# Three edits to one kernel: the first projection chunks in halves of 256 columns, the first loads on other queues and asked for earlier, and the last product of VectorE behind the last residuals

## The chip, the cores and the metric

The kernel runs on the eight NeuronCores of one Trainium2 chip, one program on every core, with no traffic between the cores. The metric is the device time of the slowest core in microseconds (us). Each core computes one of the eight prompt sequences (2048 tokens of 1024 values) and 16 of the 128 sample sequences (4 tokens each, 64 rows).

## What is computed

The reference, cut to what matters:

```python
h = x * rsqrt(mean(x * x, -1) + EPS) * norm_g           # RMSNorm, 1024 wide
proj = h @ w_in                                          # 1024 -> 3072
b_g, c_g, u, z_a, v, z_b = split(proj)                   # six parts of 512
y_a = b_g * conv3(c_g * u) * silu(z_a)                   # causal, 3 taps
pooled = windowed_mean(v, (2, 4, 8, 16)) - v             # 4 groups of 128
y_b = (pooled @ pool_w[group]) * pool_scale * silu(z_b)
y = rmsnorm(x + concat(y_a, y_b) @ w_out, final_g)
```

The tails of `c_g * u` and of `v` are returned as new states.

## The kernel before

**Tiling.** The 2048 tokens are cut into four blocks of 512 (b = 0 to 3), each of four row tiles gs of 128 tokens; the sample rows are tile 16, computed within block 0. A row tile is loaded as 128 x 1024 f32 into one of eight buffers `xt`. ScalarE squares it with a sum (`square`), GpSimd makes the reciprocal root (`rstd`), VectorE multiplies by it and by the spread gain row `gb` into a bf16 tile `xsb` (`normalise`, and for tiles 0 to 3 `first_normalise`, in two halves of 512). The tile is then turned so that the 1024 model values lie on the partitions: for tiles 0 to 3 and 16 by TensorE (`first_transposes`, `transposes`) into PSUM, from where ScalarE takes the first half and VectorE the second into `hT[0]` (`first_evacuate` on both engines); for all others by a transposing DMA on SyncE's queue (`flip`).

**Projection.** One chunk is 128 of the 3072 output columns for a block: eight matmuls, one for each 128 of the model dimension, with a 128 x 128 piece of `w_in` as weights and up to 512 tokens as the moving side. Block 0 begins with the four `v` chunks (g = 3, 2, 1, 0; `project_first(g, lo, hi)` computes the token columns lo to hi), then come the `zb` chunks with those of the sample rows, then for each j the chunks u, c, za, b. Each chunk's bank of PSUM is emptied by ScalarE (v, zb, u, za) or VectorE (c, b). The output product (`out_matmul`) of a block follows its last chunk, then comes the next block.

**What sets the order.** Every engine's instructions are written out by hand, in the order in which they stand in the block of that engine, and semaphores count each kind of step. An engine does not pass a wait, so what stands behind one waits too. ScalarE's order at the start is `square` of tiles 0, 1, 2, `first_evacuate` of 0, 1, 2, `square` 3, `first_evacuate` 3, `square` 16, and then the four `take_v`. A `zb` chunk needs the bank of the `v` chunk four places earlier, so `project(0, "zb", 3)` waits for `take_v(0, 3)`.

**Loads.** SyncE's queue asks for x0 to x3 and the constants. ScalarE's asks for the gain row alone, and at the end stores half a tile. GpSimd's queue asks for everything else: `w_piece(k)` brings a piece of `w_in` with a cast from f32 to bf16 (pieces 0 to 3 are the `v` columns of g = 3, 2, 1, 0; 4 to 7 the `zb` columns; 8 to 13 the others), then w_out, x4 to x7, the final gain. The first of these waits in program order for x0's landing (`pool.wait_ge(m_x[0], 16)`), and `rstd` of tiles 0 to 3 stands between the pieces.

**TensorE's start.** `keep_busy(n)` is n matmuls on zeros whose result nobody reads, so that the engine is at work before its data is there. `spread_gain(i)` multiplies a column of ones by the gain row into PSUM, and VectorE copies it into `gb`, in two halves.

**The end.** The last tile, 15, has three output units: 512 columns (h = 0) and two of 256 (h = 1, 2). VectorE adds each to the tile (`residual`), `times_fg_last` multiplies the first half by the final gain, `out_norm(14)` finishes tile 14 (its store is on SyncE's queue), `square_last` and `rstd` give tile 15's root, `scale_last` on ScalarE finishes its first half and `out_norm_last` on VectorE its second.

## Time and profile before

| what | us |
|---|---|
| median of three runs | 259.11 (258.97 to 260.12) |
| the profiled execution's own time | 259.01 |
| its span, slowest core (core 7) | 257.5 |
| spans of cores 0 to 7 | 257.0, 256.9, 257.1, 256.4, 256.9, 257.4, 257.1, 257.5 |
| TensorE busy in the span | 246.2 (96%) |
| VectorE, ScalarE, GpSimd busy | 158.0, 94.9, 91.4 |
| share of TensorE in the chain that ended last | 90% |
| share of DMA in that chain | 6% |

The span goes from the first instruction of the program to the last on one core; the execution's time is 1.5 us longer. All times of rows below are from the start of the span. A time such as 16.60 is when an instruction starts.

### The profile page before, as it was taken

The numbers are of one execution on the slowest core, as the hardware profiler recorded it, in microseconds if no ns is written. First come the engines' busy times: TensorE is split into PE (matmuls) and PEld (weight loads), VectorE is DVE, ScalarE is ACT, GpSimd is POOL, SyncE is SP. The second block draws the span as 40 slices with busy tenths as digits, with TensorE's granted clock in tenths as the row PEclk, the third lists the DMA queues.
The fourth block names the chain that finished last, engine by engine and source line by source line (L and its number), as shares of the span: only waits on it lengthen the run. The fifth ranks groups of instructions, "written<-read, shape, count | busy, mean of one in ns | idle before, by whom it ended". The sixth has DMA issues, their size and how long they took to land.

```text
span 257.5 us, 4313 instructions; the slowest of 8 cores (256.4 to 257.5 us)
## 1 busy us (share of the span) xinstructions
PE 246.2 (96%) x1346; PEld 115.6 (45%) x1346; DVE 158.0 (61%) x264; ACT 94.9 (37%) x181; POOL 91.4 (35%) x121
## 2 busy tenths in 40 slices
PE   6979999999999999999999999999999999999990
PEld 2336555555444444444444444444444444444450
DVE  1753308778879555968676327867776106776473
ACT  2535423232436555332234463423133322222142
POOL 1856996017114679210012785000014860000021
PEclk9999999999999999999999999999999999999996
DMA  6999999999998599600136950201034200000034
GB/s 139 230 165 172 167 164 209 167 164 244 179 262 181 138 330 258 92 11 14 28 53 227 274 181 1 45 0 42 4 122 163 86 3 0 0 0 3 0 145 182
DMA packets 22920, 31.19 MB, mean 121 GB/s; under 512 B 15361, under 2 KB 16145, under 8 KB 22386
## 3 DMA queue, kind: packets, MB, share of 16 engines
q1 hardware_dynamic: 19280, 18.50, 26.2%
q0 software_dynamic: 3472, 12.16, 25.7%
q8 instruction: 11, 0.18, 0.3%
q10 hardware_dynamic: 146, 0.27, 0.3%
q14 instruction: 11, 0.09, 0.2%
HBM read 27.05 MB, written 9.24 MB: 141 GB/s over the span
## 4 chain that ended last, share of the span: by engine, by line
PE 90%; DMA 6%; issue 1%; DVE 0%; ACT 0%; POOLq 0%; ACTq 0%; DVEq 0%
PE pP L452 64%; PE pO L506 11%; PE pP L506 10%; DMA w_in_bf<-w_in 4%; PE pP L428 3%; DMA xt<-xp 2%; PE pW L462 1%; PE pO L501 1%; DVE xt L854 0%; POOLq L119 0%; DVE xt L843 0%; ACT v_ext_s L641 0%; PE pT L407 0%; ACT junk L606 0%; PE pO L398 0%
## 5 line engine op out<-in xcount | busy, mean ns | idle before, releaser
L452 PE MATMUL pP<-hT,w_in_bf 128*128 128x512 bf16 x736 | 164.4, 379 | 0.0
L452 PEld LDWEIGHTS pP<-hT,w_in_bf 128*128 128x128 bf16 x736 | 70.9, 98 | 83.3 <-issue 0.4
L594 ACT ACTIVATE junk<-xt 128x1025 bf16<-128x1025 f32 (+1 forms) x32 | 33.9, 1060 | 53.4 <-DVE xt L843 37.1
L987 POOL TENSOR_TENSOR rh<-ssh,neghalf 128x1 f32<-128x1 f32 x16 | 9.7, 608 | 98.8 <-ACT junk L594 97.4
L805 DVE TENSOR_TENSOR cu_ext<-pP,cu_ext 128x512 f32<-128x512 f32 x16 | 11.1, 691 | 38.2 <-PE pP L452 38.2
L506 PE MATMUL pO<-w_out_bf,mix 128*128 128x512 bf16 (+1 forms) x136 | 30.1, 373 | 0.0
L506 PE MATMUL pP<-w_out_bf,mix 128*128 128x512 bf16 (+1 forms) x128 | 28.1, 372 | 0.0
L686 ACT ACTIVATE A<-cu_ext,consts_sb 128x512 f32<-128x512 f32 x16 | 11.6, 722 | 35.9 <-DVE cu_ext L805 33.5
L755 DVE SCALAR_TENSOR_TENSOR xsb<-xt,rx,gb 128x1024 bf16<-128x1024 f32 (+1 forms) x13 | 18.6, 1434 | 7.6 <-POOL rx L987 7.6
L987 POOL TENSOR_TENSOR rx<-ssx,neghalf 128x1 f32<-128x1 f32 (+1 forms) x17 | 10.7, 629 | 34.8 <-ACT junk L594 34.7
L662 ACT ACTIVATE cu_ext<-pP 128x512 f32<-128x512 f32 x16 | 9.6, 597 | 36.3 <-PE pP L452 29.4
L873 DVE SCALAR_TENSOR_TENSOR xt<-xt,rh,fgb 128x1024 f32<-128x1024 f32 x15 | 20.6, 1376 | 1.9 <-POOL rh L987 1.9
L506 PEld LDWEIGHTS pO<-w_out_bf,mix 128*128 128x128 bf16 x136 | 13.2, 98 | 14.7
L1027 POOL TENSOR_TENSOR s2buf<-v_ext 128x526 f32<-128x526 f32 (+3 forms) x16 | 18.7, 1166 | 2.6 <-ACT v_ext L641 1.5
L1027 POOL TENSOR_TENSOR s4buf<-s2buf 128x524 f32<-128x524 f32 (+5 forms) x15 | 18.4, 1224 | 2.1
L506 PEld LDWEIGHTS pP<-w_out_bf,mix 128*128 128x128 bf16 x128 | 12.5, 98 | 14.4
L843 DVE TENSOR_TENSOR xt<-pO,xt 128x512 f32<-128x512 f32 (+1 forms) x17 | 11.1, 670 | 7.7 <-PE pO L506 7.7
L653 ACT ACTIVATE sbz<-pP 128x512 f32<-128x512 f32 x16 | 9.5, 594 | 13.1 <-PE pP L452 12.8
L819 DVE SCALAR_TENSOR_TENSOR A<-cu_ext,consts_sb,A 128x512 f32<-128x512 f32 x16 | 12.4, 773 | 2.0 <-DVE A L816 0.5
L843 DVE TENSOR_TENSOR xt<-pP,xt 128x512 f32<-128x512 f32 (+1 forms) x16 | 10.6, 670 | 4.8 <-PE pP L506 4.8
L816 DVE SCALAR_TENSOR_TENSOR A<-cu_ext,consts_sb,A 128x512 f32<-128x512 f32 x16 | 12.9, 804 | 1.1 <-ACT A L686 0.9
L776 DVE SCALAR_TENSOR_TENSOR pooled<-s16buf,v_ext 128x512 bf16<-128x512 f32 x4 | 2.8, 692 | 15.8 <-POOL s16buf L1027 15.8
(104 smaller groups left out, 200.6 us busy)
## 6 DMA issues: line engine op xcount, KB each, us to landing
yp<-xt SPq DMA_DIRECT2D x15, 512.0 KB, 3.5
xt<-xp SPq DMA_DIRECT2D x12, 512.0 KB, 6.4
w_in_bf<-w_in POOLq DMA_DIRECT2D x8, 256.0 KB, 10.4
w_in_bf<-w_in POOLq DMA_DIRECT2D x4, 512.0 KB, 16.9
w_in_bf<-w_in POOLq DMA_DIRECT2D x2, 1024.0 KB, 15.7
w_out_bf<-w_out POOLq DMA_DIRECT2D x2, 1024.0 KB, 27.8
xt<-xp POOLq DMA_DIRECT2D x4, 512.0 KB, 30.2
fgb<-fg POOLq DMA_DIRECT2D x1, 512.0 KB, 36.0
```

Source lines behind the costliest of these rows:

```text
L452: ins = t.matmul(bank[:, 0:n], lhsT=w_in[:, off + kc * width:off + kc * width + 128], rhs=hT_of(b)[:, kc, 0:n], start=(kc == 0), stop=(kc ...
L506: ins = t.matmul(out_bank(gs, h)[0:m, 0:n], lhsT=mix_of(b)[:, kc, c0:c0 + m], rhs=w_out[:, side, kc, lo:lo + n], start=(i == 0), stop=(i = ...
L594: t.activation(out=junk[0:m, 0:D + 1], in_=with_eps(gs), func=AF.Square, scale=1.0 / ROOT_D, accum_out=dst[0:m, gs:gs + 1]).then_inc(a_sq. ...
L686: t.activation(out=A_of(b, j), in_=cu(b, j, 0, ntok(b)), func=AF.Copy, scale=cw[:, 3 * j:3 * j + 1]).then_inc(a_t1.up((b, j)), 1)
L755: t.scalar_tensor_tensor(out=xsb(gs)[0:m, :], in0=xtile(gs)[0:m, :], scalar=rx[0:m, gs:gs + 1], in1=gb[0:m, :], op0=ALU.mult, op1=ALU.mult ...
L805: t.tensor_tensor(out=cu_new(b, j), in0=bank_of(c), in1=cu_new(b, j), op=ALU.mult).then_inc(d_ch.up(c), 1)
L816: t.scalar_tensor_tensor(out=A, in0=cu(b, j, u, u + n), scalar=cw[:, 3 * j + 1:3 * j + 2], in1=A, op0=ALU.mult, op1=ALU.add).then_inc(d_ow ...
L819: t.scalar_tensor_tensor(out=A, in0=cu(b, j, 2 * u, 2 * u + n), scalar=cw[:, 3 * j + 2:3 * j + 3], in1=A, op0=ALU.mult, op1=ALU.add).then_ ...
L843: t.tensor_tensor(out=x, in0=out_bank(gs, h)[0:m, 0:cs.stop - cs.start], in1=x, op=ALU.add).then_inc(d_th.up((gs, h)), 1)
L873: t.scalar_tensor_tensor(out=xtile(gs)[0:m, :], in0=xtile(gs)[0:m, :], scalar=rh[0:m, gs:gs + 1], in1=fgb[0:m, :], op0=ALU.mult, op1=ALU.m ...
L987: t.tensor_tensor(out=dst[0:m, gs:gs + 1], in0=src[0:m, gs:gs + 1], in1=neghalf[0:m, :], op=ALU.pow).then_inc(done.up(gs), 1)
L1027: ins = t.tensor_tensor(out=wsb[ww][:, lo:hi], in0=in0, in1=in1, op=ALU.add)
```

## The change

- TensorE: the first `v` chunks of g = 3, 2, 1 are computed in two parts of 256 columns instead of 384 and 128. The part (g = 3, columns 0 to 256) stands before the transposes of tile 2, the parts of g = 2 and g = 1 between these and the transposes of tile 3, and then come the three second parts. The gain spread stands behind two idle matmuls instead of five, and the idle matmuls after it are dealt out anew.
- ScalarE: its queue asks for x1 and x3, which leave SyncE's. `square` 3 stands before `first_evacuate(2)`.
- VectorE: `first_normalise` waits for each half of the gain by itself. `first_evacuate(1)` stands before `first_normalise(2)`. At the end `residual(15, 1)` and `residual(15, 2)` stand before `times_fg_last`.
- GpSimd: pieces 0 and 1 are asked for before the identity matrix is made, with no wait for x0; pieces 2 and 3 each move up past one `rstd`.

```diff
--- before.py
+++ after.py
@@ -520,22 +520,21 @@
                 for gs, h in UNITS[b][:2]:
                     out_matmul(b, gs, h, 7)
 
-            keep_busy(5)
+            keep_busy(2)
             spread_gain(0)
             spread_gain(1)
+            keep_busy(3)
+            first_transposes(0)
             keep_busy(4)
-            first_transposes(0)
-            keep_busy(3)
             first_transposes(1)
-            keep_busy(4)
+            keep_busy(2)
+            project_first(3, 0, 256)
             first_transposes(2)
-            keep_busy(2)
-            project_first(3, 0, 384)
-            project_first(2, 0, 384)
+            project_first(2, 0, 256)
+            project_first(1, 0, 256)
             first_transposes(3)
-            project_first(1, 0, 384)
             for g in (3, 2, 1):
-                project_first(g, 384, 512)
+                project_first(g, 256, 512)
             project_first(0, 0, 512)
             project(0, "zb", 3)
             project(0, "zb", 2)
@@ -687,6 +686,8 @@
                              scale=cw[:, 3 * j:3 * j + 1]).then_inc(a_t1.up((b, j)), 1)
 
             t.dma_start(out=gain_row, in_=ng_d).then_inc(m_g, 16)
+            for gs in (1, 3):
+                t.dma_start(out=xt[gs][:, :], in_=xp[gs * 128:(gs + 1) * 128, :]).then_inc(m_x[gs], 16)
             act.wait_ge(p_id.sem, p_id.n("neghalf"))
             t.activation(out=junk[:, 0:1], in_=neghalf[:, 0:1], func=AF.Silu).then_inc(a_sq.up("warm"), 1)
             square("x", 0)
@@ -694,8 +695,8 @@
             square("x", 2)
             first_evacuate(0)
             first_evacuate(1)
+            square("x", 3)
             first_evacuate(2)
-            square("x", 3)
             first_evacuate(3)
             square("x", 16)
             for g in GS_DOWN:
@@ -757,8 +758,8 @@
 
             def first_normalise(gs):
                 dve.wait_ge(p_rx.sem, p_rx.n(gs))
-                dve.wait_ge(d_g.sem, d_g.n(1))
                 for h in range(2):
+                    dve.wait_ge(d_g.sem, d_g.n(h))
                     cs = slice(h * 512, (h + 1) * 512)
                     t.scalar_tensor_tensor(out=xsb(gs)[:, cs], in0=xt[gs][:, cs], scalar=rx[:, gs:gs + 1],
                                            in1=gb[:, cs], op0=ALU.mult,
@@ -889,8 +890,8 @@
             first_normalise(0)
             first_normalise(1)
             first_evacuate(0)
+            first_evacuate(1)
             first_normalise(2)
-            first_evacuate(1)
             first_evacuate(2)
             first_normalise(3)
             first_evacuate(3)
@@ -951,10 +952,10 @@
                 if b < 3:
                     out_norm(4 * b + 3)
             residual(15, 0)
+            residual(15, 1)
+            residual(15, 2)
             dve.wait_ge(d_th.sem, d_th.n((15, 0)))
             times_fg_last()
-            residual(15, 1)
-            residual(15, 2)
             out_norm(14)
             out_norm_last()
 
@@ -1030,18 +1031,17 @@
             t.memset(neghalf[:], -0.5).then_inc(p_id.up("neghalf"), 1)
             t.memset(half[:], 0.5).then_inc(p_id.up("half"), 1)
             t.memset(ones[:], 1.0).then_inc(p_id.up("ones"), 1)
+            w_piece(0)
+            w_piece(1)
             t.memset(ident_bf[:], 0.0).then_inc(p_own.up(), 1)
             pool.wait_ge(p_own.sem, p_own.n)
             t.affine_select(out=ident_bf[:], in_=ident_bf[:], compare_op=ALU.not_equal, fill=1.0, base=0,
                             pattern=[[-1, 128]], channel_multiplier=1).then_inc(p_id.up("bf"), 1)
             pool.wait_ge(p_id.sem, p_id.n("half"))
-            pool.wait_ge(m_x[0], 16)
-            w_piece(0)
-            w_piece(1)
+            w_piece(2)
             rstd("x", 0)
-            w_piece(2)
+            w_piece(3)
             rstd("x", 1)
-            w_piece(3)
             t.dma_start(out=xt_s[0:64, :], in_=xs_d[:, :]).then_inc(m_xs, 16)
             w_piece(4)
             rstd("x", 2)
@@ -1129,8 +1129,8 @@
                     t.dma_start(out=ss_other[64 * side:64 * side + 64, :],
                                 in_=ssh[64 - 64 * side:128 - 64 * side, 16:17]).then_inc(m_swap, 16)
 
-            for gs in range(4):
-                load_x(gs)
+            load_x(0)
+            load_x(2)
             t.dma_start(out=consts[:], in_=const_d).then_inc(m_const, 16)
             for gs in range(4, 8):
                 flip(gs)
```

TensorE, first rows of its program up to the first `zb` chunk; `pooled` are the idle matmuls, `ones_row` the gain spread, `ident_bf` the transposes, L428 the first `v` chunks:

```order
@@ -1,20 +1,19 @@
 L373 UNCONDITIONAL_BRANCH
-L387 MATMUL pP<-pooled 128x512 x5
+L387 MATMUL pP<-pooled 128x512 x2
 L380 MATMUL pP<-hT,ones_row 128x512 x2
-L387 MATMUL pP<-pooled 128x512 x4
+L387 MATMUL pP<-pooled 128x512 x3
```

The gain spread moves up past three idle matmuls. Further down on the same engine, from the transposes of tile 1 on (pW and pO):

```order
 L398 MATMUL pW<-ident_bf,xsb 128x128 x4
 L398 MATMUL pO<-ident_bf,xsb 128x128 x4
-L387 MATMUL pP<-pooled 128x512 x4
+L387 MATMUL pP<-pooled 128x512 x2
+L428 MATMUL pP<-hT,w_in_bf 128x256 x8
 L398 MATMUL pT<-ident_bf,xsb 128x128 x4
 L398 MATMUL pO<-ident_bf,xsb 128x128 x4
-L387 MATMUL pP<-pooled 128x512 x2
-L428 MATMUL pP<-hT,w_in_bf 128x384 x16
+L428 MATMUL pP<-hT,w_in_bf 128x256 x16
 L398 MATMUL pW<-ident_bf,xsb 128x128 x4
 L398 MATMUL pO<-ident_bf,xsb 128x128 x4
-L428 MATMUL pP<-hT,w_in_bf 128x384 x8
-L428 MATMUL pP<-hT,w_in_bf 128x128 x24
+L428 MATMUL pP<-hT,w_in_bf 128x256 x24
 L428 MATMUL pP<-hT,w_in_bf 128x512 x8
 L452 MATMUL pP<-hT,w_in_bf 128x512 x16
```

Behind the transposes of tile 3 (the second pW and pO pair) stood eight matmuls that need tiles 0 to 2 alone; now the first matmul behind them needs tile 3. VectorE at the end of its program, before the change:

```order
217 L843 TENSOR_TENSOR xt<-pP,xt 128x512
218 L847 TENSOR_TENSOR s8buf<-xt,fgb 128x512
219 L843 TENSOR_TENSOR xt<-pP,xt 128x256
220 L843 TENSOR_TENSOR xt<-pO,xt 128x256
221 L873 SCALAR_TENSOR_TENSOR xt<-xt,rh,fgb 128x1024
222 L854 SCALAR_TENSOR_TENSOR xt<-xt,rh,fgb 128x512
```

and after it:

```order
217 L844 TENSOR_TENSOR xt<-pP,xt 128x512
218 L844 TENSOR_TENSOR xt<-pP,xt 128x256
219 L844 TENSOR_TENSOR xt<-pO,xt 128x256
220 L848 TENSOR_TENSOR s8buf<-xt,fgb 128x512
221 L874 SCALAR_TENSOR_TENSOR xt<-xt,rh,fgb 128x1024
222 L855 SCALAR_TENSOR_TENSOR xt<-xt,rh,fgb 128x512
```

The product with the final gain (s8buf) moves behind the two residuals of 256 columns, and `out_norm(14)` (128x1024) still follows.

## Rows read from the trace of the kernel before

**Rows 1.** Chain of waits, core 7: start us, us, what.

```profile
6.61 9.85 DMA w_in_bf<-w_in
...
16.60 2.76 PE pP L428 x16
...
24.32 3.45 PE pP L452 x16
...
82.15 15.65 PE pP L452 x72
```

**Rows 2.** Timeline, core 7, 11 to 23 us: start us, us, engine line operation, idle before.

```profile
11.17 1.06 ACT L594 ACTIVATE junk<-xt 128x1025 bf16<-128x1025 f32 x1 [1.42 <-DMA xt<-xp]
...
12.70 0.59 ACT L620 ACTIVATE hT<-pW 128x512 bf16<-128x512 bf16 x1
...
19.79 4.53 PE L428 MATMUL pP<-hT,w_in_bf 128*128 128x384 bf16 x40
19.91 0.42 DVE L769 COPY hT<-pO 128x512 bf16<-128x512 bf16 x1 [1.53 <-PE pO L398]
...
22.09 1.06 ACT L594 ACTIVATE junk<-xt 64x1025 bf16<-64x1025 f32 x1 [1.82 <-DMA xt<-xs]
```

**Rows 3.** Timeline of core 1, TensorE.

```profile
15.71 2.76 PE L428 MATMUL pP<-hT,w_in_bf 128*128 128x384 bf16 x16 [0.40 <-DVE hT L769]
...
23.36 3.62 PE L452 MATMUL pP<-hT,w_in_bf 128*128 128x512 bf16 x16
```

**Rows 4.** DMA issues, core 7: x3 at 2.46, w_piece(0) at 6.61, w_piece(2) at 8.43; last figure us to landing.

```profile
xt<-xp SPq DMA_DIRECT2D x1, 512.0 KB, 9.8
w_in_bf<-w_in POOLq DMA_DIRECT2D x1, 256.0 KB, 9.9
w_in_bf<-w_in POOLq DMA_DIRECT2D x1, 256.0 KB, 11.2
```

**Rows 5.** Core 1: GpSimd's timeline at 4.94 us, and w_piece(0)'s landing.

```profile
4.94 1.30 POOL L968 DMA_DIRECT2D w_in_bf<-w_in  x2 [2.99 <-DMA xt<-xp]
...
w_in_bf<-w_in POOLq DMA_DIRECT2D x1, 256.0 KB, 9.5
```

**Rows 6.** DMA queues (packets, MB, share): core 7, 2.4 to 10.5 us; core 1, 5.7 to 9.7.

```profile
q1 hardware_dynamic: 504, 1.88, 98.0%
...
q1 hardware_dynamic: 311, 1.08, 97.0%
```

**Rows 7.** Stretches, core 7: busy (x) of PE, PEld, DVE, ACT, POOL; PEclk, DMA share, GB/s.

```profile
6.00:6.50 0.50, 0.50 (x2) 0.33 (x1) 0.08 (x1) 0.31 (x1) 0.00 (x0) 1.00 0.18 74
...
8.70:9.20 0.50, 0.50 (x3) 0.15 (x1) 0.40 (x2) 0.50 (x1) 0.30 (x1) 1.00 0.18 41
...
42.00:78.00 36.00, 36.00 (x261) 17.94 (x258) 28.45 (x63) 11.87 (x28) 9.19 (x16) 1.00 1.02 199
```

**Rows 8.** Core 7, 75 to 79 us, timeline; the last flip's landing; core 5, TensorE.

```profile
75.67 1.06 ACT L594 ACTIVATE junk<-xt 128x1025 bf16<-128x1025 f32 x1 [0.59 <-DMA xt<-xp]
...
77.74 1.28 DVE L755 SCALAR_TENSOR_TENSOR xsb<-xt,rx,gb 128x1024 bf16<-128x1024 f32 x1
...
hT<-xsb SPq DMA_TRANSPOSE x1, 2.8
...
82.09 2.10 PE L452 MATMUL pP<-hT,w_in_bf 128*128 128x512 bf16 x9
```

**Rows 9.** Timeline, core 7, the end.

```profile
250.20 0.69 DVE L847 TENSOR_TENSOR s8buf<-xt,fgb 128x512 f32<-128x512 f32 x1 [0.46 <-DVE xt L843]
...
251.14 0.41 DVE L843 TENSOR_TENSOR xt<-pO,xt 128x256 f32<-128x256 f32 x1
251.47 1.27 DVE L873 SCALAR_TENSOR_TENSOR xt<-xt,rh,fgb 128x1024 f32<-128x1024 f32 x1
...
254.17 0.33 SPq L1173 DMA_DIRECT2D yp<-xt  x1
```

**Rows 10.** DMA, core 7, 253.4 to 256.6 us: all packets.

```profile
DMA packets 432, 1.05 MB, mean 328 GB/s; under 512 B 48, under 2 KB 48, under 8 KB 432
```

## The prediction

> **What bounds the kernel now.** The chain of waits, read first, is TensorE nearly from end to end: it starts at 16.60 us with the first `v` matmuls, reaches the first `zb` chunk at 24.3 and the second block at 82.1 without a pause that counts [rows 1]. A change before 16.6 us shortens the kernel only if that whole stream starts earlier and nothing later in block 0 stops it again. So there are three things to read: what opens the stream, what could stop it, and what follows its end.
>
> What opens it differs by core. On core 7 it is the landing of `w_piece(0)`, asked for at 6.61 and 9.9 us under way [rows 1, 4]. On core 1, as on the others, it is tile 2's evacuation by VectorE, at 15.71, and the piece had landed at 4.94 + 9.5 = 14.4 [rows 3, 5].
>
> What could stop it, by queues. x0 to x3 and the constants are all asked for by 3.3 us. On core 7 the hardware queue passes 504 packets from 2.4 to 10.5 us, and GpSimd's queue none, though its pieces were asked for from 6.61 on; core 1 asked at 4.94 and still shows none up to 9.7 [rows 4 to 6]. Asking 1.7 us earlier did not bring the weights earlier. They were served behind the x tiles. From then on the DMA engines are full: a share of 1.02 from 42 to 78 us [rows 7]. That stream ends with x4 to x7, and x7 decides the second block: it lands at 75.67, is normalised from 77.74 to 79.02, its flip takes 2.8 us, and lands at 81.9, against a second block that begins at 82.1 on core 7 and 82.09 on core 5 [rows 1, 8]. **This is a second gate, 0.2 us behind the first.** Only two stretches of the early stream are nearly empty, 6.0 to 6.5 and 8.7 to 9.2, each with a share of 0.18 [rows 7].
>
> **The change part by part.**
>
> *TensorE's order.* The matmuls stay the same in columns: 16384, in 24.3 - 16.6 - 0.4 (transposes of tile 3) = 7.3 us, so 0.9 us for 8 x 256. Two things are added behind the start T0. The transposes of tile 2 now lie within the stream: 0.4 us. And the cover over tile 3's evacuation is gone: before, the matmuls at 19.79 ran on while VectorE copied until 20.33 [rows 2]; now the next matmul needs that copy, so TensorE stands still for 20.33 - 19.79 = 0.55 us. The first `v` chunks end at T0 + 7.3 + 0.4 + 0.4 + 0.55 = T0 + 8.7, where it was T0 + 7.7. So T0 must come 1.0 us earlier to gain nothing: 15.6 on core 7, 14.7 on core 1.
>
> *T0.* It needs tiles 0 and 1 evacuated and piece 0. ScalarE's order did not change there: `square` of tile 2 stands ahead of both evacuations, so x2's landing decides. Before, the square began at 11.17 and the evacuation of tile 1 ended at 13.3 [rows 2]. The spread of the gain and its waits by halves bring tile 0 forward by up to a microsecond, but that is hidden by this square; I cost them at nothing, and if x2 did come sooner they would be worth having. x2 now shares the engines with x3 instead of going ahead of it. It lands between 11.1 as now and x3's 2.46 + 9.8 = 12.3 [rows 4]; from there the square (1.06 and the read of its sum, 1.25), two evacuations of 0.6: T0 between 13.3 and 14.7. I take 14.2, nearer the later end, because two loads that share end together.
>
> *The early pieces.* Their landing is what no row shows. Above: as before, 14.4 for piece 0 on core 1, and on core 7 16.5, with piece 2 at 8.43 + 11.2 = 19.6 [rows 4, 5]. Below: asked for 5.3 us earlier, they land 5.3 us earlier. TensorE wants piece 2 at T0 + 0.9 + 0.4 + 0.9 = 16.4. With piece 2 in time the chunks end at 14.2 + 8.7 = 22.9; at 19.6 on core 7 they end at 19.7 + 0.9 + 0.4 + 0.55 + 4.5 = 26.1. I take 17.4, between them, because the pieces are now queued with the x tiles and not behind them: 17.4 + 6.4 = 23.8, 0.5 before the 24.3 of core 7 and 0.4 after the 23.36 of core 1.
>
> *Tile 3.* `square` 3 before `first_evacuate(2)`, and on VectorE the evacuation of tile 1 before the normalising of tile 2, shorten chains that end before the transposes of tile 3 are reached. Nothing.
>
> *What a gain meets.* `take_v(0, 3)` stands behind the square of the sample tile, at 22.09, which waits for xs [rows 2]. xs keeps its place in the queue, so `zb` begins no sooner than about 23.7. Then the second gate: at 82.09 on core 5 the flip has just landed. So what is gained at the start counts by at most 0.1 to 0.4 us, unless the DMA stream as a whole moves. It can: with two hardware queues and GpSimd's filled from the outset the two empty stretches may close, 1.0 us at most, 0 at least. I take 0.3. **Sum for TensorE: -0.3 us.**
>
> *The end.* `times_fg_last` started at 250.20 and took 0.69, and the last residual ended at 251.55 behind it; without it that residual ends at about 251.2, 0.35 earlier, and with it the square, the root and ScalarE's store. But `out_norm(14)`, begun at 251.47 for 1.27 us, now follows the product at 251.9 and ends at 253.15 instead of 252.74; then `out_norm_last` ends 0.2 earlier than before, so SyncE's last store leaves at 254.0 instead of 254.17 [rows 9]. Tile 14's 512 KB store leaves 0.4 later, and it stands ahead of the other two on engines that move 1.05 MB in 3.2 us [rows 10]. If the chain binds, -0.2; if the engines do, +0.4. I take +0.1.
>
> **Sum:** 259.01 (the profiled execution) - 0.3 + 0.1 = 258.8. The execution lies 0.1 under the median of 259.11; I leave that.
>
> **The rivals.**
>
> *Sharing delays the x tiles (slower).* The mechanism: every queue gets its turn, and seven loads asked for by 3.5 us share what four had. Seven times 128 packets at 504 in 8.1 us [rows 6] are 14.4 us; x2, x3, x0, x1 and two pieces are through after 768, at 14.7, and x2 lands 1.8 later, as x3 does now, at 16.5. Tile 3's chain (ScalarE's square behind tile 1's evacuation, 16.5 + 1.25 + 1.2 + 1.25, root 0.75, normalising 1.4, transposes and copy 0.9) ends at 23.3, the chunks at 27.8. If GpSimd's queue joins only 4.2 us after it is asked, as its first packets do now (after 10.5 for 6.61), x2 lands near 13 and the chunks end at 24.1. The middle, 26.0, is 1.8 more than now, and 260.9 in all. It decides from an x2 that lands after about 13.5. Against it: a waiting queue took nothing from the one ahead [rows 5, 6]. The Trainium skill (DMA: Bandwidth & Descriptors, Queues, rings and completion order) says that each DMA engine takes its queues in turn, a packet from each. By that rule this rival would be the likeliest; the rows of before do not agree, with no packet of GpSimd's in 3.9 us beside a queue that was a fifth full for a while.
>
> *The pieces don't come sooner (no change of the loads).* If GpSimd's packets start when the x tiles are through whatever is asked, pieces land as now. A core like core 1 then ends its chunks at 24.4 instead of 23.4, at the level of core 7 now, and core 7's own case costs up to 1.8. The slowest core begins the second block 0.3 later: 259.4. For it: two cores with different asking times and the same landing. It is also how the change would not do what it says.
>
> *The stream moves by all of both empty stretches (faster).* Pieces and x tiles early, x7 1.0 us earlier, the second block at 81.0, with the end at +0 to -0.2: 257.8. For it: the two stretches are there with loads waiting; against it: nothing shows what made them, and x2 and xs must come earlier too.
>
> **How the numbers follow.** Forecast 0.50, its own range 258.1 to 259.6; no sooner pieces 0.20 (259.4, up to 260.9 if core 7's case recurs); full stream 0.17 (257.2 to 258.1); sharing 0.13 (259.3 to 262.4). A measurement of this kernel tells about 0.5%, 1.3 us, from no change: faster is under 257.8, slower over 260.4. Faster: 0.13 of the full stream's 0.17 and 0.03 of the forecast's, 0.16. Slower: 0.08 of sharing and 0.02 of the late pieces, 0.10. Same: 0.74. Range 257.4 to 260.5, which leaves 0.1 out at either side.
>
> **What would show it.** Right: a first `v` matmul near 14.2, a still stretch of about 0.55 us behind the transposes of tile 3, `zb` from about 23.8, the last flip of the first four within 0.4 us of the second block's start, and tile 14's store 0.4 us later. GpSimd's first packets before 6 us, with x2 after 13.5, would show the sharing; first packets after 10 the late pieces; x7 landed before 74.7 the full stream. The forecast is wrong if the second block begins outside 81.4 to 82.4 on the slowest core, or if the end behind the last matmul changes by over 0.4.

## The result and the profile after

| | median us | runs |
|---|---|---|
| kernel before, measured beside it | 259.28 | 258.74 to 260.46, six |
| changed kernel | 262.58 | 262.24 to 262.91, six |
| ratio | 1.0106 | 1.0077 to 1.0134 |

The change makes the kernel slower by 1.1%, 2.8 us by the ratio (the two medians differ by 3.3 us, which the interval includes); the prediction said 258.8, and at most 260.5. The profiled execution took 262.44, 3.43 more than that of before. The slowest core is now core 4, with a span of 260.9.

The chain of waits, core 4 (start us, us, what), answers to [rows 1]:

```profile
1.63 9.87 DMA xt<-xp
...
16.61 1.79 PE pP L428 x8
19.26 2.34 PE pP L428 x16
22.76 4.51 PE pP L428 x32
27.27 3.45 PE pP L452 x16
...
85.21 15.65 PE pP L452 x72
```

The chain used to go through a weight piece. Now it goes through the load of an x tile, asked for at 1.63 and landed 9.87 us later, at 11.5: x1, the first of the two that ScalarE's queue now asks for. TensorE's stream starts where it did, at 16.6, not 2.4 us sooner. But `zb` begins at 27.1, not at 24.3, and the second block at 85.2, not at 82.1. From there to the end nothing changed but the tail.

The timeline of core 4 from 9 to 27 us answers to [rows 2] and [rows 3]:

```profile
9.43 1.36 PE L387 MATMUL pP<-pooled 128*128 128x512 bf16 x4
...
11.64 1.06 ACT L593 ACTIVATE junk<-xt 128x1025 bf16<-128x1025 f32 x1 [5.67 <-DMA xt<-xp]
...
12.94 0.56 POOL L988 TENSOR_TENSOR rx<-ssx,neghalf 128x1 f32<-128x1 f32 x1 [5.71 <-ACT junk L593]
...
13.61 1.41 DVE L764 SCALAR_TENSOR_TENSOR xsb<-xt,rx,gb 128x512 bf16<-128x512 f32 x2 [4.71 <-POOL rx L988]
...
14.51 0.58 PE L398 MATMUL pW<-ident_bf,xsb 128*128 128x128 bf16 x4 [3.72 <-DVE xsb L764]
...
16.54 1.87 PE L428 MATMUL pP<-hT,w_in_bf 128*128 128x256 bf16 x8
...
18.20 0.63 PE L398 MATMUL pT<-ident_bf,xsb 128*128 128x128 bf16 x4
...
19.05 2.55 PE L428 MATMUL pP<-hT,w_in_bf 128*128 128x256 bf16 x16
...
22.15 0.42 DVE L770 COPY hT<-pO 128x512 bf16<-128x512 bf16 x1 [1.04 <-PE pO L398]
...
22.76 4.51 PE L428 MATMUL pP<-hT,w_in_bf 128*128 128x256 bf16 x32 [0.72 <-DVE hT L770]
```

Read the brackets downwards: one late load stops four engines in turn. ScalarE has waited 5.67 us for x1, GpSimd for ScalarE's square, VectorE for the root, and TensorE 3.72 us for the normalised tile. Then read the durations. Eight matmuls of 256 columns stand at 1.87 us, where [rows 3] had sixteen of 384 in 2.76: 0.91 us per 1000 columns against 0.45. The granted clock, the column behind the five busy times, says why. Stretches of core 4 (columns as in [rows 7]):

```profile
8.40:10.80 2.40, 2.31 (x12) 1.11 (x12) 0.50 (x1) 0.00 (x0) 0.00 (x0) 1.00 1.02 215
10.80:14.50 3.70, 0.00 (x0) 0.02 (x1) 0.89 (x2) 2.77 (x5) 1.56 (x3) 0.87 1.06 208
14.50:16.50 2.00, 1.91 (x10) 0.88 (x10) 1.50 (x4) 1.33 (x3) 1.48 (x3) 0.50 1.10 166
...
18.40:21.50 3.10, 3.10 (x27) 2.61 (x25) 1.75 (x3) 0.60 (x1) 3.10 (x7) 0.69 1.05 174
21.50:27.10 5.60, 4.88 (x41) 3.52 (x40) 2.63 (x3) 3.42 (x6) 3.79 (x5) 1.00 1.08 162
```

TensorE did nothing from 10.8 to 14.5 (busy 0.00 of 3.70). In that stretch its clock fell from 2.4 to 1.2 GHz, and it stayed at 0.50 until well into the first `v` chunks. That column has to be read with the durations. The trace records the clock from its first rise on, which was at 10.1 us on core 4, and what lies before that is printed as 1.00, though three idle matmuls at 6.71 took 1.46 us, the pace of the lower level. On cores 1, 5 and 7 of the changed kernel the first rise comes only at 19.1 to 20.6 us: there the clock did not fall in the stop, it had not risen before it. Core 1:

```profile
9.86 1.91 PE L387 MATMUL pP<-pooled 128*128 128x512 bf16 x4
14.35 0.59 PE L398 MATMUL pW<-ident_bf,xsb 128*128 128x128 bf16 x4 [2.58 <-DVE xsb L764]
16.38 1.87 PE L428 MATMUL pP<-hT,w_in_bf 128*128 128x256 bf16 x8
```

In the kernel before, the first rise was at 11.0 to 14.2 us on all eight cores and no fall followed it before the last microseconds.

Where the packets went, core 4 (queue, packets, MB, share of the 16 engines), first 4 to 7 us, then 7 to 10.5, then 10.5 to 14.5, answers to [rows 6]:

```profile
q10 hardware_dynamic: 45, 0.18, 54.3%
q1 hardware_dynamic: 65, 0.26, 42.8%
...
q0 software_dynamic: 88, 0.18, 45.1%
q10 hardware_dynamic: 121, 0.44, 33.1%
q1 hardware_dynamic: 116, 0.21, 18.4%
...
q0 software_dynamic: 211, 0.37, 70.3%
q10 hardware_dynamic: 120, 0.42, 29.2%
q1 hardware_dynamic: 86, 0.04, 5.2%
```

q1 is SyncE's queue (x0, x2, constants), q10 ScalarE's (x1, x3), q0 GpSimd's (the weights). From 7 us on, GpSimd's queue moves packets beside the two others. Before, no packet of it was seen up to 10.5 [rows 6], but there the window of [rows 6] ends. The same core from 10.5 to 12.2 us, just before x3 landed at 12.3:

```profile
q0 software_dynamic: 58, 0.12, 59.2%
q1 hardware_dynamic: 213, 0.28, 50.8%
```

So the weights shared with x3 already in the kernel before. On its eight cores 62 to 89 of GpSimd's packets began before x3 had landed; in the changed kernel 322 to 420 did.

The end, core 4, answers to [rows 9]:

```profile
254.14 0.68 DVE L848 TENSOR_TENSOR s8buf<-xt,fgb 128x512 f32<-128x512 f32 x1
...
254.74 1.28 DVE L874 SCALAR_TENSOR_TENSOR xt<-xt,rh,fgb 128x1024 f32<-128x1024 f32 x1
...
255.38 1.04 POOL L988 TENSOR_TENSOR rh<-ssh,neghalf 128x1 f32<-128x1 f32 x1 [1.01 <-ACT junk L605]
...
257.42 0.33 SPq L1173 DMA_DIRECT2D yp<-xt  x1
```

From the start of the last matmul to the end of the span it is now 7.12 to 7.51 us on the eight cores; before, 6.92 to 7.22. So of the 3.43 us, 3.06 lie before the second block (85.15 on core 4 against the 82.09 of [rows 8], which core 7 has to 0.01) and 0.37 in the tail (7.48 on core 4 against 7.11 on core 7 before).

### The profile page after: what moved, and what is told of

It is laid out like the page before. It is cut to its first block, busy times and chain, and to the rows that moved or that the text cites. A ratio compares the mean times of both kernels' runs of the same rounds, so it can differ in the third digit from the quotient of the medians.

```text
span 260.9 us, 4299 instructions; the slowest of 8 cores (259.0 to 260.9 us)
## 1 busy us (share of the span) xinstructions
PE 246.6 (95%) x1339; PEld 117.3 (45%) x1339; DVE 157.2 (60%) x264; ACT 95.7 (37%) x181; POOL 91.5 (35%) x121
## 4 chain that ended last, share of the span: by engine, by line
PE 90%; DMA 4%; DVE 1%; issue 1%; ACT 1%; POOL 0%; POOLq 0%; ACTq 0%; DVEq 0%
PE pP L452 63%; PE pO L506 11%; PE pP L506 9%; DMA xt<-xp 4%; PE pP L428 3%; PE pW L462 1%; PE pO L501 1%; PE pO L398 0%; POOLq L119 0%; DVE xt L874 0%; PE pP L387 0%; PE pW L398 0%; DVE xsb L764 0%; DVE xt L844 0%; DVE xt L855 0%
## 5 line engine op out<-in xcount | busy, mean ns | idle before, releaser
L685 ACT ACTIVATE A<-cu_ext,consts_sb 128x512 f32<-128x512 f32 x16 | 11.5, 722 | 35.8 <-DVE cu_ext L806 33.5
L988 POOL TENSOR_TENSOR rx<-ssx,neghalf 128x1 f32<-128x1 f32 (+1 forms) x17 | 11.7, 687 | 36.4 <-ACT junk L593 36.4
L874 DVE SCALAR_TENSOR_TENSOR xt<-xt,rh,fgb 128x1024 f32<-128x1024 f32 x15 | 20.6, 1376 | 1.9 <-POOL rh L988 1.9
L1028 POOL TENSOR_TENSOR s2buf<-v_ext 128x526 f32<-128x526 f32 (+3 forms) x16 | 18.0, 1126 | 3.4 <-ACT v_ext L640 2.3
L506 PEld LDWEIGHTS pP<-w_out_bf,mix 128*128 128x128 bf16 x128 | 12.5, 98 | 14.5
L652 ACT ACTIVATE sbz<-pP 128x512 f32<-128x512 f32 x16 | 9.5, 596 | 14.2 <-PE pP L452 14.0
L640 ACT ACTIVATE v_ext<-pP 128x512 f32<-128x512 f32 x16 | 9.5, 595 | 12.1 <-PE pP L452 10.1
L844 DVE TENSOR_TENSOR xt<-pP,xt 128x512 f32<-128x512 f32 (+1 forms) x16 | 10.6, 669 | 5.0 <-PE pP L506 4.8
L820 DVE SCALAR_TENSOR_TENSOR A<-cu_ext,consts_sb,A 128x512 f32<-128x512 f32 x16 | 12.4, 774 | 1.7
L817 DVE SCALAR_TENSOR_TENSOR A<-cu_ext,consts_sb,A 128x512 f32<-128x512 f32 x16 | 12.1, 756 | 1.1 <-ACT A L685 0.9
## 6 DMA issues: line engine op xcount, KB each, us to landing
xt<-xp ACTq DMA_DIRECT2D x2, 512.0 KB, 11.4
```

What stands on the lines that cost most here:

```text
L506: ins = t.matmul(out_bank(gs, h)[0:m, 0:n], lhsT=mix_of(b)[:, kc, c0:c0 + m], rhs=w_out[:, side, kc, lo:lo + n], start=(i == 0), stop=(i = ...
L685: t.activation(out=A_of(b, j), in_=cu(b, j, 0, ntok(b)), func=AF.Copy, scale=cw[:, 3 * j:3 * j + 1]).then_inc(a_t1.up((b, j)), 1)
L817: t.scalar_tensor_tensor(out=A, in0=cu(b, j, u, u + n), scalar=cw[:, 3 * j + 1:3 * j + 2], in1=A, op0=ALU.mult, op1=ALU.add).then_inc(d_ow ...
L820: t.scalar_tensor_tensor(out=A, in0=cu(b, j, 2 * u, 2 * u + n), scalar=cw[:, 3 * j + 2:3 * j + 3], in1=A, op0=ALU.mult, op1=ALU.add).then_ ...
L844: t.tensor_tensor(out=x, in0=out_bank(gs, h)[0:m, 0:cs.stop - cs.start], in1=x, op=ALU.add).then_inc(d_th.up((gs, h)), 1)
L874: t.scalar_tensor_tensor(out=xtile(gs)[0:m, :], in0=xtile(gs)[0:m, :], scalar=rh[0:m, gs:gs + 1], in1=fgb[0:m, :], op0=ALU.mult, op1=ALU.m ...
```

## The experiments

Three questions. Which of the four edits makes it slower? Is the late start a matter of shared DMA engines? How much is TensorE's clock? Each ratio is against the kernel before, run on the same chip; in brackets its 95% interval.

**e1: the loads as before, all else of the change.**

```diff
-            w_piece(0)
-            w_piece(1)
             t.memset(ident_bf[:], 0.0)
 ...
+            pool.wait_ge(m_x[0], 16)
+            w_piece(0)
+            w_piece(1)
```

```diff
-            for gs in (1, 3):
-                t.dma_start(out=xt[gs][:, :], in_=xp[gs * 128:(gs + 1) * 128, :])
 ...
-            load_x(0)
-            load_x(2)
+            for gs in range(4):
+                load_x(gs)
```

> The change with all loads asked for as before (x1 and x3 on SyncE's queue, the first weights behind x0), the rest of the change kept. Theory A, the loads are the cause: x1 lands by 9.5 us again, TensorE's wait for it shrinks under 2 us, its clock does not fall, the first zb chunk begins at 23.0 to 24.6 and the time is 258.6 to 259.8. Theory B, the order of the first chunks (the lost cover over tile 3's evacuation and the second set of transposes in the stream) is the cause: the first zb chunk stays at 26 or later and the time at 261.5 or more.

1.0046 [1.0025 to 1.0067]. x1 lands at 6.7 to 9.0 again. The first `v` matmul comes at 14.0 to 15.9 over the eight cores, near where the prediction had wanted it, and still the kernel is slower than before. On all eight it waits there for piece 0, for 0.72 to 2.81 us, and on three of them the first 8 x 256 columns then take 1.84 to 1.86 us. Over half of the loss is the loads; the rest is in what e1 keeps: TensorE's order, the fewer idle matmuls and the new end.

**e2: only the early weights of the two load edits; x1 and x3 stay with SyncE.** All else as in the change; its edit is the second half of e1's.

> The change with x1 and x3 back on SyncE's queue, weights still asked for at once. If the second hardware queue is what delays x1 (its first packets came 2.8 us after the ask): x1 lands at 7 to 9.5, x3 at 13 to 14, first zb chunk 24 to 24.8, time 259.3 to 260.3. If the early weights delay x1: it still lands at 11, and the time stays above 261.5.

1.0115 [1.0062 to 1.0167]. x1 lands at 6.3 to 8.6, but x2 at 13.1 to 14.1 and x3 at 16.1 to 18.9. The early weights delay whatever tile stands behind x1 in the same queue; ScalarE's queue only chose which one that is.

**e3: only x1 and x3 on ScalarE's queue; the weights as before.** All else as in the change; its edit is the first half of e1's.

> The change with the weights asked for behind x0 as before, x1 and x3 still on ScalarE's queue. If the second hardware queue is the cause: x1 still lands at 10 to 11.5, the clock still falls, time 261 to 262.6. If the early weights are the cause: x1 lands by 9 and the time is under 260.

1.0038 [1.0015 to 1.0061]: the same as e1. x1 lands at 9.3 to 10.8 here, later than in e1, but as the first `v` matmul has to wait for piece 0 in e1, a later x1 is hidden: it comes at 14.2 to 15.8 here. Beside the new order the split costs nothing more. The early weights are the difference to 1.0106, 0.68% or 1.8 us.

**e7: the kernel before, with nothing but the early weights** (pieces 0 to 2, and the wait for x0 gone).

```diff
+            w_piece(0)
+            w_piece(1)
             t.memset(ident_bf[:], 0.0)
 ...
-            pool.wait_ge(m_x[0], 16)
-            w_piece(0)
-            w_piece(1)
+            w_piece(2)
             rstd("x", 0)
-            w_piece(2)
+            w_piece(3)
             rstd("x", 1)
-            w_piece(3)
```

> The kernel before with one edit, pieces 0, 1 and 2 asked for at once. If the queues take turns: x2 lands at 13 to 14 instead of 10 to 11 and x3 at 16 to 18; the first v matmuls, which need tile 2 here, begin at 17.5 to 18.5 instead of 15.2 to 16.6, and the time is 1.3 to 2.5 above before. If the early asking only hurts with the new order of chunks, it is within 0.5 of before.

1.0108 [1.0083 to 1.0133]: as much as the whole change loses, by this one edit. (The losses of the edits do not add up: e7's 1.08% and e1's 0.46% are more than 1.06%.) Core 5, first the packets from 5 to 8 us, then its timeline:

```profile
q1 hardware_dynamic: 130, 0.45, 56.2%
q0 software_dynamic: 64, 0.13, 41.1%
...
14.32 1.06 ACT L594 ACTIVATE junk<-xt 128x1025 bf16<-128x1025 f32 x1 [4.92 <-DMA xt<-xp]
...
17.18 0.58 PE L398 MATMUL pT<-ident_bf,xsb 128*128 128x128 bf16 x4 [2.81 <-DVE xsb L763]
```

Where the x tiles had the engines to themselves, GpSimd's queue now has 41% of them. x2's square begins at 14.32 (11.17 in [rows 2]), TensorE stands still for 2.81 us behind it, and the granted clock of this core is 0.50 from 18 to 20 us. Piece 0 lands at 10.6 to 12.9, over 3 us sooner than before. Nobody waits for it there.

**e8: the kernel before, with nothing but the split onto ScalarE's queue.**

```diff
+            for gs in (1, 3):
+                t.dma_start(out=xt[gs][:, :], in_=xp[gs * 128:(gs + 1) * 128, :])
 ...
-            for gs in range(4):
-                load_x(gs)
+            load_x(0)
+            load_x(2)
```

> The kernel before with one edit, x1 and x3 on ScalarE's queue. If the second hardware queue neither moves more nor costs: x1 lands at 9 to 10 instead of 7 to 9.4, x2 and x3 as before, and as tile 2 opens the stream the time is within 0.3 of before. If it fills the empty stretches of the early DMA stream: x3 lands before 11 and the time is 0.3 to 0.6 under before.

1.0033 [1.0019 to 1.0048]. x1 lands at 9.1 to 10.3, where it had 7.0 to 9.4, and x2 at 8.7 to 10.1, where it had 9.4 to 11.2. Tile 1's chain is late, and the first `v` matmul comes at 16.1 to 17.9. Two loads that share end together: that x2 gains is what the prediction wanted, but x1 pays for it, and x1's square stands ahead of x2's on ScalarE.

**e15: piece 0 alone ahead of the wait for x0** (on e12, below).

```diff
+            w_piece(0)
             pool.wait_ge(m_x[0], 16)
-            w_piece(0)
             w_piece(1)
```

> e12 with piece 0 alone asked for before the wait for x0. If each piece asked for early takes its turns from the x tiles, 128 packets of it are in front of x2: x2 lands about 1 us later than in e12 and piece 0 by 13, the first v matmul begins within 0.5 us of e12's, and the ratio is 0.998 to 1.002. If only the three together delay x2 (a full queue), x2 keeps its time and the ratio is 0.996 to 0.998.

1.0050 [1.0026 to 1.0075], where e12 without it has 0.9978 on another chip, and e14, on the same chip, 1.0002. Neither expectation quite holds: x2 lands at 9.1 to 12.2, so it is delayed on some cores only, but x3 at 12.8 to 15.1 on all of them (10.9 to 12.3 in e12). The slowest core begins the second block some 0.5 us later. Part of that is an edit that e12 had taken over: `square` 3 stands ahead of `first_evacuate(2)`, so that ScalarE now holds tile 2 back while it waits for x3. On five cores the first `v` matmul waits 0.7 to 1.4 us for that evacuation, as on core 5:

```profile
15.21 1.06 ACT L594 ACTIVATE junk<-xt 128x1025 bf16<-128x1025 f32 x1 [1.15 <-DMA xt<-xp]
16.27 0.58 ACT L620 ACTIVATE hT<-pT 128x512 bf16<-128x512 bf16 x1
17.20 1.46 PE L428 MATMUL pP<-hT,w_in_bf 128*128 128x384 bf16 x8 [0.92 <-ACT hT L620]
```

So one early piece is dear already, in this order of squares; what it costs with the squares as before was not run.

**e4 and e11: the clock.** e4 is the change with 14 idle matmuls, not 4, between the transposes of tiles 0 and 1, which is where TensorE stood still. e11 does the same to e7, with 16 for 4 behind tile 1.

```diff
             first_transposes(0)
-            keep_busy(4)
+            keep_busy(14)
             first_transposes(1)
```

> The change with 14 idle matmuls instead of 4 between the transposes of tiles 0 and 1, so that TensorE has work while x1 is on its way. If the clock's fall to half between 13.4 and 20.5 us is a term of its own: the granted clock stays at 1.00, the part of 8 x 256 columns takes 0.9 instead of 1.87 us, and the time falls by 1.2 to 2.0, to 260.6 to 261.4. If x1 and the weights alone set the end of the first chunks, it changes by under 0.4.

> The kernel before with early weights (1.0108), with 16 idle matmuls instead of 4 behind tile 1's transposes, so that the clock does not fall while TensorE waits for x2. If the loss has two parts, late x2 and the clock: the granted clock stays at 1.00, the time is 1.004 to 1.008. If late x2 alone makes it, it stays at 1.010 or above.

e4: 1.0063 [1.0034 to 1.0091]; e11: 1.0071 [1.0045 to 1.0097]. TensorE of core 4 in e4:

```profile
9.38 4.56 PE L387 MATMUL pP<-pooled 128*128 128x512 bf16 x14
15.23 0.38 PE L398 MATMUL pW<-ident_bf,xsb 128*128 128x128 bf16 x4 [1.29 <-DVE xsb L764]
...
17.06 1.03 PE L428 MATMUL pP<-hT,w_in_bf 128*128 128x256 bf16 x8 [0.35 <-DVE hT L770]
```

The tiles are as late as in the change, and the matmul behind them begins no sooner (17.06 here, 16.54 there). But eight of them take 1.03 us, not 1.87, and so they do on all eight cores. Work that is of no use and adds nothing to the output wins back 1.1 us in the one pair and 1.0 in the other. Each is a difference of two ratios, uncertain by about 1.0 us; the durations in the traces are the firmer evidence. In e11 the 0.7% that is left is the late x tile itself; in e4 the 0.6% holds the cost of the order too.

**e9, e10, e6: three tries at the order's own cost.** e9 is e1 with 14 idle matmuls, e10 is e9 with `project_first(1, 0, 256)` put behind the transposes of tile 3, and e6 is that last edit on e3:

```diff
-            project_first(1, 0, 256)
             first_transposes(3)
+            project_first(1, 0, 256)
```

> The run with loads as before and the new order (1.0046), with 14 idle matmuls instead of 4 between the transposes of tiles 0 and 1. If the late rise of TensorE's clock is most of what the new order costs: the first 8 x 256 columns take 0.9 to 1.0 instead of up to 1.87 us and the time falls to 1.000 to 1.002 of before. If the wait for piece 2 and the lost cover are most of it, it stays at 1.003 or above.

> As the run before this in the list, and the first half of chunk 1 behind the transposes of tile 3. With the clock up, the cover shows: the stop behind tile 3's transposes is gone, 0.3 to 0.7 us under that run. If the first chunks end by piece 2's landing (about 18) plus what follows it, nothing changes between the two.

> As the run with late weights and x1, x3 on ScalarE's queue (1.0038), with the first half of chunk 1 (eight matmuls of 256 columns) moved behind the transposes of tile 3, so that these matmuls cover its evacuation. If the lost cover is a term: the stop of 0.72 us behind the transposes of tile 3 is gone, piece 2 is waited for later, and the time falls by 0.5 to 1.0, to the level of before or 0.2 under. If the end of the first chunks hangs on the pieces alone, it stays.

e9: 1.0057 [1.0037 to 1.0078], e10: 1.0066 [1.0045 to 1.0087], e6: 1.0044 [1.0021 to 1.0067], against 1.0046 and 1.0038 of their bases. None gains. In e9 the first 8 x 256 columns take 1.03 us on every core, and the time stays over 1.003: so the low clock is not most of what e1 loses. How large a part it is, e9 does not tell, since its idle matmuls cost something themselves. Where TensorE's clock had not risen yet, the fourteen ran at the lower pace. On cores 0, 5 and 6 they lasted to between 15.4 and 16.0 and held the first `v` matmul back themselves, to 16.6 to 17.3. In e10 and e6 the stop behind tile 3's transposes goes, and on several cores one of 0.42 to 0.46 comes ahead of them. They left the order's cost open. It took e13 and e14.

**e5 and e12: the small edits.** e5 is the kernel before with the waits for the gain by halves, `square` 3 and VectorE's evacuation of tile 1 moved, and the new end. e12 is e5 with the old end:

```diff
+            dve.wait_ge(d_th.sem, d_th.n((15, 0)))
+            times_fg_last()
             residual(15, 1)
             residual(15, 2)
-            dve.wait_ge(d_th.sem, d_th.n((15, 0)))
-            times_fg_last()
```

> Loads and TensorE's order as before; left of the change are the gain's waits by halves, square 3 and tile 1's evacuation moved up, and the two last residuals ahead of the product. Theory: these cost nothing, the end adds 0 to 0.2, and the time is within 0.3 of before. If one of them carries a part of the loss, it is 0.5 or more above.

> The small edits alone (1.0005), with the end of VectorE's program as before. That run began the second block by 81.6 on every core, 0.5 under before's latest, and had 7.4 to 7.6 us behind the last matmul's start, where before had 6.9 to 7.2. If the later store of tile 14 makes those 0.4 us: 6.9 to 7.2 again and a time of 0.998 to 0.9995. If it is that all cores store at once there: it stays at 7.4 or more and the time at 1.000.

e5: 1.0005 [0.9987 to 1.0024]; e12: 0.9978 [0.9960 to 0.9997]. From the last matmul's start to the end it is 7.39 to 7.57 us in e5 and 6.65 to 7.12 in e12. So the new end costs some 0.6 us against e12. e12 is the one version of fifteen that beats the kernel before, by 0.2%, with an interval that nearly touches no change, and e14 below, which holds the same edits, does not; a gain is not shown. The end of e12, core 0:

```profile
250.91 1.28 DVE L873 SCALAR_TENSOR_TENSOR xt<-xt,rh,fgb 128x1024 f32<-128x1024 f32 x1
...
252.11 0.55 POOL L987 TENSOR_TENSOR rh<-ssh,neghalf 128x1 f32<-128x1 f32 x1 [1.01 <-ACT junk L606]
```

The root, one column of 128 values on GpSimd, takes 0.55 us here. It took 1.04 in the changed kernel at 255.38, under `out_norm(14)`, which ran from 254.74 to 256.02. In both kernels the root starts 1.97 us behind the last matmul's start. What differs is when VectorE's instruction ends: 2.05 here, 2.60 there.

**e13 and e14: the order and the idle matmuls apart.** Both are e12 with one thing more. e13 has the new chunks (256 columns, the new places of the transposes) and 18 idle matmuls as before. e14 has the old chunks and the change's fewer idle matmuls. The edit of e13 on e12:

```diff
             first_transposes(1)
-            keep_busy(4)
+            keep_busy(6)
+            project_first(3, 0, 256)
             first_transposes(2)
-            keep_busy(2)
-            project_first(3, 0, 384)
-            project_first(2, 0, 384)
+            project_first(2, 0, 256)
+            project_first(1, 0, 256)
             first_transposes(3)
-            project_first(1, 0, 384)
             for g in (3, 2, 1):
-                project_first(g, 384, 512)
+                project_first(g, 256, 512)
```

and that of e14:

```diff
-            keep_busy(5)
+            keep_busy(2)
             spread_gain(0)
             spread_gain(1)
+            keep_busy(3)
+            first_transposes(0)
             keep_busy(4)
-            first_transposes(0)
-            keep_busy(3)
             first_transposes(1)
-            keep_busy(4)
+            keep_busy(2)
```

> The small edits with the old tail (e12), plus the new order of the first chunks alone; the idle matmuls stay at 5, 4, 3 and then 6, 18 as before. If the order itself costs (the wait for piece 2 and the stop of 0.7 us behind tile 3's transposes), the ratio is 1.002 to 1.005, the stop stands in the trace, and the second block begins 0.8 us or more later than in e12. If the fewer idle matmuls cost, through the clock, the ratio is that of e12, 0.998, within 0.001.

> The small edits with the old tail (e12), the old order of the chunks, and the change's fewer idle matmuls (2, 3, 4, 2 and the 2 behind tile 2's transposes). If the fewer idle matmuls cost, the granted clock or the pace of the first v matmuls is lower for longer and the ratio is 1.001 to 1.004. If the order is what costs, the ratio stays at 0.998 within 0.001.

e13: 1.0059 [1.0045 to 1.0072]; e14: 1.0002 [0.9988 to 1.0016]; on one chip, side by side. It is the order, 0.57% or 1.5 us: e13 has as many idle matmuls as the kernel before and loses 0.59% to it. e14 lies between its two expectations, and its interval reaches into both, so the fewer idle matmuls may cost 0.2% or nothing. Its trace shows no low pace: the first 16 `v` matmuls take 2.76 us on every core. TensorE of core 5, in e13 and then in e12:

```profile
14.90 1.03 PE L428 MATMUL pP<-hT,w_in_bf 128*128 128x256 bf16 x8 [1.00 <-DMA w_in_bf<-w_in]
...
17.33 1.03 PE L428 MATMUL pP<-hT,w_in_bf 128*128 128x256 bf16 x8 [0.95 <-DMA w_in_bf<-w_in]
18.68 1.03 PE L428 MATMUL pP<-hT,w_in_bf 128*128 128x256 bf16 x8 [0.31 <-DMA w_in_bf<-w_in]
...
20.88 4.51 PE L428 MATMUL pP<-hT,w_in_bf 128*128 128x256 bf16 x32 [0.72 <-DVE hT L768]
25.23 2.97 PE L452 MATMUL pP<-hT,w_in_bf 128*128 128x512 bf16 x13
```

```profile
15.91 2.93 PE L428 MATMUL pP<-hT,w_in_bf 128*128 128x384 bf16 x16 [0.35 <-DVE hT L769]
...
19.22 4.53 PE L428 MATMUL pP<-hT,w_in_bf 128*128 128x384 bf16 x40
23.88 3.61 PE L452 MATMUL pP<-hT,w_in_bf 128*128 128x512 bf16 x16
```

The new order starts 1.01 us sooner and is done 1.35 later. Its matmuls meet each weight piece at its landing: 0.95 + 0.31 us of stops within the stream, 0.72 behind the transposes of tile 3, and the 0.4 of tile 2's transposes: 2.38, against the 2.36 that the two rows differ by. Core 5 is the slowest; most of the others have one stop for piece 2, of 0.5 to 1.2 us, and the 0.72. A stream that starts earlier on data that is no earlier only moves its waits inside. Over the eight cores the second block begins at 81.66 to 83.27 in e13, and at 81.25 to 82.18 in e12.

## Why the prediction was wrong

By its own steps, on core 4 of the changed kernel unless another is named.

- **T0 (the first `v` matmul), taken at 14.2 from the landing of x2: wrong, and the main failure.** T0 was 16.54. The step looked at x2 alone and had it share with x3. x2 came as well as before (9.3 to 11.4 over the cores). But the first tile behind x0 was now x1, on ScalarE's queue: it came at 10.8 to 12.1, 3 us later than before, and its square stands ahead of x2's on ScalarE. About 2 us of that are the split (9.3 to 10.8 in e3), the rest the early weights. With the loads as before tile 1 is evacuated by 12.0 to 14.9 (e1), so the chain of squares and evacuations was about as read; the landing that feeds it was not. That T0 is 14.0 to 15.9 in e1 is piece 0's doing, and does not test the chain.
- **"They were served behind the x tiles": the reading under it, wrong.** In [rows 5, 6] GpSimd had asked at 4.94 and 6.61 and its queue showed no packet up to 9.7 and 10.5. That was read as a queue that waits until the other is through. The windows ended too soon: over the cores its first packets came at 9.7 to 10.9, and x3 landed at 11.2 to 12.4. Asked at 1.64, GpSimd's first packets come at 7.1 to 8.1 in the changed kernel and at 5.1 to 6.4 in e7, while the x tiles are still under way, and then it shares. From asking to the first packet it is 2.6 to 6.5 us over all runs; what sets it no run shows. In the kernel before, this delay and the wait for x0, which the change took out, kept the weights away until x2 was nearly in.
- **The early pieces, piece 2 taken at 17.4.** It landed at 17.5 to 18.8, hardly sooner than the 17.5 to 19.7 of before; piece 0 at 13.4 to 14.2. With T0 so late nobody waited for either. The term's wait of 0.9 us (22.9 to 23.8) did not arise.
- **The order's two terms, 0.4 and 0.55: right, and the second under-sized at 0.72.** It is 0.72 or 0.68 on every core; the extra is the time from the copy's end to the next matmul, which the step left out. From T0 to `zb` the prediction had 8.7 us. The row has 27.11 - 16.54 = 10.57, of which 1.8 are the low clock (the pieces up to tile 3's transposes take 1.66, 0.85 and 2.38 us where they need 0.9, 0.4 and 1.8), which leaves 8.8.
- **TensorE's clock: not in the prediction at all.** It priced the waits and left out the pace at which the engine works behind them. e4 and e11 put it at 1.0 to 1.1 us, each by a difference that is uncertain by about as much. That adds up: the chunks were to end at 23.8 and ended at 27.1. T0 is 2.3 of that, the clock 1.8, and the wait that did not arise takes 0.9 off; 3.2 of the 3.3. Over the eight cores the way from T0 to the second block is 67.5 to 68.8 us, and 67.0 in e4, so the clock costs 0.5 to 1.8 there, and core 4 is near the upper end.
- **The gates behind the start.** xs and the flip of tile 7 were to swallow a gain. There was none. The last flip lands at 81.6 to 83.3, 1.7 us or more ahead of the second block, on every core.
- **The stream, -0.3: not shown.** x7 lands at 75.3 to 76.4, no sooner than before.
- **The tail, +0.1, bounds -0.2 and +0.4.** +0.37 between the slowest cores, and about +0.6 from e12 to e5. The last residual did come sooner, and tile 14's store 0.2 later against the kernel before; but SyncE's last store leaves 4.00 us behind the last matmuls and not 3.82 (before), where 0.2 less was forecast. The term took the root as it was; under `out_norm(14)` it lasts 1.04 us, not 0.55. The mechanism of the upper bound, full engines, has little part in it: from e12 to e5 that store leaves 0.49 later and lands 0.6 later.
- **The gain's waits, tile 3: costed at nothing, right within what can be told** (e12, 0.9978, takes them in). But the place of `square` 3 is not free where x3 is late (e15).

The rival "sharing delays the x tiles", given 0.13 and 260.9, is what happened. Its mechanism holds in e2, e7 and e15, and GpSimd's packets beside the others with a late x tile are in the rows above. The sign that it named is not: the first packets came after 6 us, at 7.1 to 8.1, and x2 by 11.4, not after 13.5. The late tile was x1. In e7 x2 is at 12.7 to 14.2. By the rule of the Trainium skill beside it (DMA: Bandwidth & Descriptors, Queues, rings and completion order), by which each engine takes the queues in turn, the trace of the change agrees from 7 to 10.5 us, where the three queues passed 88, 121 and 116 packets; from 10.5 to 14.5 the counts are 211, 120 and 86, not equal turns, though x3 was under way throughout. Another place of that page of the Trainium skill (Issuing engines are not separate DMA queues) has the consequence: loads asked for by several engines run on the same DMA engines and interleave. e8 bears it out at +0.33%. The rival was still under-priced, by 1.5 us against the profiled execution. Its middle had the first chunks end at 26.0, and they ended at 27.1; the 1.8 us of the clock, which it too left out, are more than that. Another 0.3 are the tail.

What stays open: e8's loss of 0.33% is not seen on top of e1 (e3). The traces point to piece 0, which holds the first `v` matmul in e1 and hides x1 there, but no run tests that. In e13 and e12 the measured ratios differ by more (0.8%) than e13 and e14, which stand side by side (0.57%); the second is the safer one.

## What to carry to other kernels

A queue that shows no packets is not a queue that yields: before moving a load ahead, look for what keeps it out (here a wait for x0, and 2.6 to 6.5 us from asking to the first packet), look on until it does show packets, and price what it takes from the loads that someone is waiting for. Starting a stream earlier pays only if all that it consumes comes earlier too; list the landings it needs in order, and set the start by the last of them. And give a stop of TensorE like these (2.5 to 3.7 us in the changed kernel) a second price, that of the lower clock behind it, and read it from the durations of the matmuls; a row of idle matmuls is the cheap test of how large it is.

## What the runs showed that was not expected

- **The weights held the engines longer than the x tiles beside them.** From 7 to 14.5 us on core 4 of the changed kernel GpSimd's queue passed 88 + 211 packets for 0.451 x 16 x 3.5 + 0.703 x 16 x 4 = 70 us of engine time, 0.24 us each; ScalarE's 121 + 120 for 37 us, 0.15 each. By the profile's count of bytes each of the first carries 1.8 KB and each of the others 3.6. The weights took 58% of the engines' time and a third of the bytes so counted. Two things limit this. The profile counts a piece as 256 KB, its size in bf16; as f32, in which it is read, it is 512 KB like an x tile. And the time of a packet is no fixed price: in the kernel before, the x packets alone took 0.25 us each (504 in 98% of 16 x 8.1 us [rows 6]).
- **From asking to the first packet takes different times.** In the changed kernel SyncE's first x packets came 1.0 to 1.4 us after it asked, ScalarE's 2.7 to 3.4 us after (asked at 1.63, first at 4.3 to 5.0, though two packets of the gain had passed its queue by 2.8), GpSimd's 5.4 to 6.5 us after, and in e7 3.5 to 4.7. It is not a constant of the engine: asked at 7.98 (e1, core 1), GpSimd's first packet came after 2.6 us. What makes ScalarE's later than SyncE's was not tried.
- **A 128-value root on GpSimd doubles under a VectorE instruction.** On core 4 of the changed kernel the root at 16.97 takes 1.07 us beside a normalising from 16.20 to 17.61; the root at 255.38 takes 1.04 beside `out_norm(14)`; at 12.94, with VectorE idle, it takes 0.56. In the first two it ends 0.43 and 0.40 us after VectorE's instruction does. The Trainium skill (SBUF — State Buffer, Who interferes with whom) says that a VectorE instruction with two SBUF inputs contends with a GpSimd instruction that reads SBUF, because its second input comes through the shared read interface, and that the shared pair is an exclusive lock. The trace agrees, with these 0.43 and 0.40, and e12 against e5 prices it.
- **A stop on VectorE that depends on nothing near it.** In the kernel before `times_fg_last` stood 0.46 us behind the residual ahead of it [rows 9]; in e12, whose code there is the same, it follows 0.1 us behind (at 249.64), and the last square begins 0.3 us sooner. Of the kernels with the old end, e12 to e15 have it so, and e7, e8 and e11, like the kernel before, have the 0.46. The first four have the small edits, with four more waits on VectorE far ahead of this place, and the others do not. The cause is open; but some of what e12 gains is this, and not what its edits were made for.
